# Layer 0's cached attention: two pages side by side in 64 partitions each

### What is the reference?

```python
def _gather_pages(pool, page_table):
    g = pool[page_table]
    return g.reshape(g.shape[0], g.shape[1] * g.shape[2], *g.shape[3:])

    # differential attention, sample group: q_pos = 1024 + 0..7
    k_all = k if past_k is None else jnp.concatenate([past_k, k], axis=1)
    v_all = v if past_v is None else jnp.concatenate([past_v, v], axis=1)
    mask = k_pos[None, :] <= bpos[:, None]
    s = jnp.einsum('bqhcd,bkhcd->bhcqk', bq, k).astype(F32) * (HD_A ** -0.5)
    p = jax.nn.softmax(jnp.where(mask, s, -jnp.inf), axis=-1)
    a = p[:, :, 0] - lam * p[:, :, 1]
    return jnp.einsum('bhqk,bkhe->bqhe', a.astype(v.dtype), v)
```

### What does the change do?

A page now fills 64 partitions with two tokens each, a run of 8 KB per partition. An even page of a batch goes to partitions 0 to 63, the odd page after it to partitions 64 to 127, of the same two buffers. So each buffer holds the even or the odd tokens of two pages. The transposes of a buffer wait for both pages of its pair, and a pair's two loads wait until both its buffers have been read. Keys and values are laid out alike.

```diff
-        k_landed = [S(f"page_landed{s}") for s in range(NPAGE)]
+        k_landed = [S(f"page_landed{s}") for s in range(NPAGE // 2)]
...
+        def two_tokens(pages, j, slots, cache, pg):
+
+            rows, pair = slice(64 * (j % 2), 64 * (j % 2) + 64), slots + j - j % 2
+            return (pages[rows, pair:pair + 2, :].rearrange("p s n -> p (s n)"),
+                    cache[0, bass.ds(pg, 1)].rearrange("a (p u) h d -> (a p) (u h d)", u=2))
...
-                        sp.wait_ge(*at("page_turn0_mm", b * 16 + (2 * j + 2 - 16)))
-                    sp.dma_start(kpage[:, j, :], cache_a_k[0, bass.ds(pg, 1)].rearrange("a p h d -> (a p) (h d)"))\
-                      .then_inc(k_landed[j], 16)
+                        sp.wait_ge(*at("page_turn0_mm", b * 16 + (2 * (j | 1) + 2 - 16)))
+                    sp.dma_start(*two_tokens(kpage, j, 0, cache_a_k, pg)).then_inc(k_landed[j // 2], 16)
...
             sp.wait_ge(*at("page_turn0_mm", 16 * DB))
-            for j in range(2):
-                sp.sem_inc(k_landed[j], 16)
+            sp.sem_inc(k_landed[0], 32)
...
-                pool.dma_start(vpage[:, par * NPAGE + j, :],
-                               cache_a_v[0, bass.ds(pg, 1)].rearrange("a p h d -> (a p) (h d)"))\
-                    .then_inc(v_landed[par], 16)
+                pool.dma_start(*two_tokens(vpage, j, par * NPAGE, cache_a_v, pg)).then_inc(v_landed[par], 16)
...
-                pe.wait_ge(k_landed[j], b * 16 + 16)
+                pe.wait_ge(k_landed[j // 2], b * 32 + 32)
...
-                    pe.wait_ge(k_landed[r], 16 * DB + 16 + 16 * 2 * NPAGE)
+                    pe.wait_ge(k_landed[r], 32 * (DB + 1 - r) + 16 * 2 * NPAGE)
```

### What does the profiler show before the change?

One profiled execution on the slowest core, in us unless ns is written; L12 is line 12 of the kernel. 1 busy time (PEld: TensorE's weight loads), 2 busy tenths in 40 slices (PEclk: granted clock), 3 DMA queues, 4 the chain that ended last, 5 costly groups with the idle time before them and its releaser, 6 DMA issues.

```text
span 1352.6 us, 21645 instructions
## 1 busy us (share of the span) xinstructions
PE 1209.7 (89%) x7359; PEld 611.8 (45%) x7360; DVE 482.0 (36%) x1047; ACT 343.3 (25%) x747; POOL 126.3 (9%) x240
## 2 busy tenths in 40 slices
PE   7999999998969999988799996888969999988885
PEld 3445666665533333333355453556443333333333
DVE  1011656564441111111461787454261111111154
ACT  1112444444012112111123143545111112111211
POOL 1111112110100000000331351000100000000000
PEclk9999999998969999999899997999979999999988
DMA  9965799968439799999756012447646989999741
GB/s 342 418 221 175 268 374 346 383 234 308 173 147 398 286 402 402 402 403 400 254 177 197 28 58 79 115 120 245 219 187 263 373 317 403 399 401 402 293 122 39
DMA packets 144226, 364.32 MB, mean 269 GB/s; under 512 B 14832, under 2 KB 31248, under 8 KB 138784
## 3 DMA queue, kind: packets, MB, share of 16 engines
q1 hardware_dynamic: 124912, 294.18, 58.6%
q0 software_dynamic: 16560, 60.39, 12.5%
q10 hardware_dynamic: 2688, 8.91, 1.7%
HBM read 341.48 MB, written 21.97 MB: 269 GB/s over the span
## 4 chain that ended last, share of the span: by engine, by line
PE 56%; SPq 15%; DVE 6%; DMA 5%; issue 5%; ACT 3%; POOL 0%; DVEq 0%; ACTq 0%; POOLq 0%
PE PS L1019 11%; SPq L418 8%; PE PS L1040 6%; PE PS L1234 6%; PE PS L1174 5%; PE PS L932 5%; PE PS L963 5%; PE PS L822 4%; DMA ring<-in_moe_w_up 3%; SPq L374 3%; PE PS L876 3%; SPq L474 2%; PE PS L835 2%; SPq L429 1%; PE PS L1022 1%
## 5 line engine op out<-in xcount | busy, mean ns | idle before, releaser
L1019 PE MATMUL PS<-ring,QKV 128*64 128x512 f32 (+1 forms) x512 | 228.0, 593 | 22.3 <-DMA ring<-in_moe_w_up 18.5
L1022 PE MATMUL PS<-ring,QKV 128*64 128x512 f32 (+1 forms) x512 | 228.3, 594 | 0.0
L1484 ACT ACTIVATE QKV<-PS 128x512 f32<-128x512 f32 (+4 forms) x180 | 95.0, 528 | 360.3 <-PE PS L1040 106.1
L1019 PEld LDWEIGHTS PS<-ring,QKV 128*64 128x64 f32 (+1 forms) x512 | 70.3, 140 | 165.3 <-issue 157.8
L1040 PE MATMUL PS<-ring,QKV 128*64 128x512 f32 (+1 forms) x512 | 123.8, 598 | 0.2
L963 PE MATMUL PS<-X,QKV 128*64 128x512 f32 x432 | 103.9, 614 | 3.1 <-DVE QKV L2197 3.1
L2206 DVE TENSOR_TENSOR QKV<-QKV,PS 64x512 f32<-64x512 f32 (+1 forms) x32 | 21.7, 679 | 229.7 <-ACT QKV L1642 229.7
L2211 DVE COPY QKV<-PS 64x512 f32<-64x512 f32 (+1 forms) x32 | 22.2, 693 | 186.4 <-PE PS L1040 186.4
L733 PE MATMUL PS<-ring,XT 128*128 128x512 f32 (+1 forms) x320 | 87.7, 489 | 0.0
L1484 ACT ACTIVATE KP<-PS 128x512 f32<-128x512 f32 (+1 forms) x114 | 64.5, 579 | 80.3 <-PE PS L822 50.8
L1642 ACT ACTIVATE QKV<-PS 64x512 f32<-64x512 f32 (+1 forms) x32 | 18.9, 591 | 238.6 <-PE PS L1022 238.6
(11 more groups left out here) (318 smaller groups left out, 1478.4 us busy)
## 6 DMA issues: line engine op xcount, KB each, us to landing
ring<-in_moe_w_gate SPq DMA_DIRECT2D x64, 1024.0 KB, 14.4
ring<-in_moe_w_up SPq DMA_DIRECT2D x64, 1024.0 KB, 14.5
ring<-in_moe_w_down SPq DMA_DIRECT2D x32, 2048.0 KB, 15.6
ring<-in_cache_a_k SPq DMA_DIRECT2D x64, 512.0 KB, 8.5
ring<-in_cache_a_v POOLq DMA_DIRECT2D x64, 512.0 KB, 8.4
ring<-in_a_w_in SPq DMA_DIRECT2D x5, 2048.0 KB, 24.0
places<-OR POOLq DMA_DIRECT2D x8, 1024.0 KB, 17.1
ring<-in_ple_gate_w SPq DMA_DIRECT2D x4, 2048.0 KB, 16.9
```

The costliest lines, as they stand in the source:

```text
L1019: ins = pe.matmul(PS[0:m, 0, :], XE[:, k, 0:m], wg[:, k, :], start=(k == 0), stop=(k == KD - 1))
L1022: ins = pe.matmul(PS[p1:p1 + m, 1, :], XE[:, k, 0:m], wu[:, k, :], start=(k == 0), stop=(k == KD - 1))
L1484: ins = act.activation(dst, src, ACT.Copy) if scale is None else \
```

### What were the times without the change?

| | us |
|---|---|
| time, median of three | 1353.02 |
| span of the profiled execution | 1352.6 |
| TensorE busy in it | 1209.7 (89%) |
| VectorE busy | 482.0 (36%) |
| ScalarE busy | 343.3 (25%) |
| GpSimd busy | 126.3 (9%) |
| TensorE idle before the transposes (L822) | 8.2 for its own issue, 2.2 for VectorE |
| issue of the load of the samples' x (64 partitions) | 1.81 |
| first to last score of a page (L835) | 131.5 to 306.6 |
| first to last product with values (L876) | 150.0 to 315.4 |

### Faster or slower?

Slower: a run takes 4.8% more time than it did.

The kernel after takes 1422.93 us, the median of four runs (1412.49 to 1439.0), against 1353.86 us before in the same comparison. The ratio is 1.0478, with a 95% interval from 1.0435 to 1.0521; the longest run, a disturbed one, is left out of the ratio. The profiled execution took 1412.49 us, its span is 1410.8 us, 58.2 us more than before.

The account below looks back on a forecast made before the run. The prediction took the cached-attention stretch to become bound by its loads: 48.9 MB at 270 GB/s on average need 182 us, 43 more than before. From 1352 us it forecast 1396 us, range 1350 to 1455.

Parts of the forecast that it names:

- TensorE sets the pace before and never waits for a page: Cached attention, 158 to 296.6 us: TensorE busy 126.77 of 138.60 us, so faster loads can buy nothing.
- the pairwise waits fit into the cycle: Cached attention: waiting in pairs shifts requests by one page of a some 23 us cycle; landing takes 8.4 to 8.5 us.
- the dip around the one early load into 64 partitions: Load of the samples' x, issued at 1.81 us: from 6 to 8 us the rate drops to 199 and 207 GB/s.
- half the bytes would go at 203 and half at 401 GB/s: Cached attention: queues partly fill opposite halves, 270 GB/s on average, so the stretch needs 182 us, 43 more.
- the forecast's own sum: Cached attention, 158 to 296.6 us: 48.9 MB divided by the load rate, compared with 138.6 us.
- The rival by the Trainium skill: Cached attention: two transfers to both halves gain only 6% together, loss nearer 90 us; no chance of its own given.
- The way to no loss: Cached attention: queues settle on opposite halves, 8 KB runs move well, pages arrive ahead of TensorE; time stays 1352 us.

### Why was the prediction right in its direction and short in its size?

The main cause: a page sent to one half of the partitions loads at a little over half the rate (the key queue alone moved 225 GB/s, and 393 when its pages filled all 128 partitions, with the DMA engines full both times), and with both queues doing so the DMA engines, all busy, move 244 GB/s from 158 to 296.6 us of the kernel, in layer 0's attention, where the same stretch had used 353. With the pages spread over every second partition instead, all else of the change kept, the rate was 352 GB/s and the kernel took 1354.02 us against 1353.98 before; with the halves kept and the runs cut back to 4 KB it took 1408.48, in a single run.

- That TensorE sets the pace before and never waits for a page, so faster loads buy nothing: right. The kernel with every second partition has the 8 KB runs, moves 352 GB/s, and shows no gain (ratio 0.9993, 0.9973 to 1.0012).
- That the pairwise waits fit into the cycle: right within a small bound. With those waits alone the kernel took 1356.78 us, ratio 1.0019 (1.0005 to 1.0032).
- That a load into one half goes at about 203 GB/s, read from the dip around the one early load into 64 partitions: right in kind, a little low. One queue of half pages alone moved 225 GB/s with the engines' share at 1.01. That the figure came so near is in part luck: in the 2 us of the dip the engines moved 0.41 MB, and that load is only 0.26 MB, so others are in the rate.
- That half the bytes would go at 203 and half at 401 GB/s because the two queues would happen to fill opposite halves, 270 on average: this is the step that failed. The 401 was read where almost half of the bytes were stores (7.43 of 16.05 MB, from 20 to 60 us), though pages over all partitions come close to it: 415 for both queues from 190 to 200 us. With pages in halves both queues together moved 244 GB/s, only 8% more than one alone. Put into the forecast's own sum, 48.9 MB at 244 GB/s need 200 us, 62 more than 138.6 instead of 43 more; the end of the stage moved by 59.3 us, from 315.8 to 375.1, and the profiled span by 58.2. So 1396 us was too low for a median of 1422.93 (the profiled execution, the shortest of four, took 1412.49), within the range of 1350 to 1455.
- The rival by the Trainium skill, SBUF — State Buffer, "Can I just issue two DMAs to hit both halves?", was that two such loads gain 6% together. Here both queues gain 8% over one (244 against 225 GB/s), 13% with runs of 4 KB (254), so the trace agrees in kind. The estimate of 90 us from that rule was too high, mainly because it started from 203 GB/s for one queue; from 225 the same rule gives an estimate of 67 us, against the 59.3 measured.
- The way to no loss, queues settling on opposite halves, didn't come about: in the stretch the engines' share stays at 1.02 and the rate far below 353. Whether the two queues ever filled opposite halves at one time, no view shows.

Why the two queues don't add up is shown in part. All 16 engines are busy while one queue alone writes one half after the other, so there is no idle engine that a second queue could take. With the value pages alone in halves, and keys over all partitions, the kernel still took 1415.22 us: the two queues got as many packets each (453 and 464 in 20 us), and a packet of the key queue took 254 ns on average instead of 148. The Trainium skill, DMA: Bandwidth & Descriptors, "Issuing engines are not separate DMA queues", says that loads issued by different engines run on the same 16 DMA engines and interleave; those packet counts agree. What a key packet waits for while values go to one half is not shown by any run. That the key queue gets only its share fits with the keys being what stalls, and not the values with their room of two batches.

TensorE's clock fell as well: granted at 0.89 on average in the stretch from 158 to 296.6 us, where before it was 1.00. After a wait of 4.42 us for a key page, eight transposes took 1.97 us where they had taken 1.02, and the clock granted from 194.3 to 196.4 us is 0.50, the lower of its two levels (1.2 GHz). From 126 us to the end of the last products with values TensorE was idle 36 us longer and busy 24 us longer than before (196.61 against 172.77 for the same work), which together are the loss of this stage. As the DMA engines are full from 158 to 296.6 us, the lower clock is taken as a consequence of the stall, in which the 24 us would otherwise have been spent waiting; that is argued, and no run held the clock to show it.

### What carries over to other kernels?

Look at which partitions a load fills before counting its packets and runs: 64 partitions in one half cost here almost a third of the rate (244 GB/s against the 353 that the kernel had used), 64 partitions spread by a step of two cost nothing. A load that was off the critical path with 23 us per cycle and 8.5 us of landing came onto it when its rate fell below what the stage consumes. The slow loads of one queue also slowed the other queue here (1415.22 us with the value pages alone in halves), so room on the slow queue didn't protect the rest.

### What did the runs show of the hardware?

- One queue that writes 64 neighbouring partitions, in turn the lower and the upper half, moved 225 GB/s with all DMA engines busy (share 1.01 to 1.03), with packets of 8 KB and of 4 KB alike. Two such queues moved 244 to 254.
- The same pages on every second partition moved 352 GB/s at a share of 0.90, as much as the kernel used.
- The Trainium skill, SBUF — State Buffer, "Door 1: The DMA port swizzle", says that it counts how many of 16 ports the partitions reach, and that one half reaches eight. The drop from 393 GB/s with pages over all partitions to 225 with pages in one half, one queue alone both times, agrees with that.
- Two queues shared the engines about packet by packet (453 with runs of 8 KB, 464 with runs of 4 KB in 20 us, small packets counted), so the queue with longer packets got more bytes (2.95 against 1.70 MB). Packets of the queue whose pages filled all partitions took 254 ns on average beside loads into one half, 148 to 159 ns otherwise.
